# Attention heads by pairs, with the own-token projections as fp32 matmuls in two column tiles and the sample's part on VectorE

### What is the reference?

```
u = rms_norm(h, g_pre)
z = u @ w_in                      # qa ka va za qr kr vr zr ga gb
# attention: 3 groups x 8 heads of 128, windows (128,1) (512,4) (2048,16), ALiBi
ya = mix(dilated_attention(qa, ka, va)) * silu(za)
# retention: 8 heads of 256, decay gamma_h
yr = norm(retention(qr, kr, vr)) * g_ret * silu(zr)
merged = sigmoid(ga) * (ya @ w_a_out) + sigmoid(gb) * (yr @ w_r_out)
h = h + rms_norm(merged @ w_o, g_post)
h = h + sigmoid(h @ w_ple_gate) * (p @ w_ple_proj)
```

### What was edited?

- Heads go by pairs. A `qk` block now holds two k-tiles of both heads (1024 columns), a `vz` block four k-tiles of both heads (512 columns); `qr` blocks hold 1024 columns in the same way.
- `qk`, `vz` and `qr` blocks are no longer split. Each k-tile is multiplied in fp32 for the 64 own tokens twice, once with output partitions 0 to 63 (first head) and once with 64 to 127 (second head).
- The sample token's row of these projections is made by VectorE: a multiply and add of each block by one scalar per partition, summed over partitions on TensorE by matmuls against ones.
- Scores, softmax, transposes and values are done once for a pair, on 128 rows.
- The ring has seven slots instead of five, and the order of blocks is new: the next pair's `qk` blocks (after the last pair, `qr` blocks) lie between `k` and `v` blocks.
- Of the 21 cache copies, three are issued for each pair, and nine in the retention part.

```diff
-SLOTS = 5
+SLOTS = 7
...
-    out = []
-    for h in range(H):
-        out += [("qk", 4 * h + j) for j in range(4)]
-        out += [(k, h) for k in ("k0", "k1", "v0", "v1")]
-        if h % 2 == 0:
-            out += [("vz", 2 * h + j) for j in range(4)]
-    for i in range(4):
-        out += [("qr", 4 * i + j) for j in range(4)]
-        out += [("kvc", b) for b in KVC_AFTER_QR[i]]
+    out = [("qk", i) for i in range(8)]
+    for p in range(PAIRS):
+        a, b = 2 * p, 2 * p + 1
+        later = [("qk", 8 * p + 8 + i) for i in range(8)] if p < PAIRS - 1 else [("qr", i) for i in range(8)]
+        out += [("k0", a), ("k1", a)] + [("vz", 4 * p + i) for i in range(4)]
+        out += [("k0", b), ("k1", b)] + later[0:3]
+        out += [("v0", a), ("v1", a)] + later[3:6]
+        out += [("v0", b)] + later[6:8] + [("v1", b)]
+    out += [("qr", i) for i in range(8, 12)] + [("kvc", 0)] + [("qr", i) for i in range(12, 16)] + [("kvc", b) for b in range(1, 4)]
...
-SPLIT_KINDS = ("qk", "k0", "v0", "vz", "qr", "kvc", "zr", "ga", "gb", "a", "r", "o", "gate")
+SPLIT_KINDS = ("k0", "v0", "kvc", "zr", "ga", "gb", "a", "r", "o", "gate")
 SPLIT = [b for b in BLOCKS if b[0] in SPLIT_KINDS]
 DIRECT = [b for b in BLOCKS if b[0] not in SPLIT_KINDS]
+TILED = [b for b in BLOCKS if b[0] in ("qk", "vz", "qr")]
...
+                if last in tiled_no:
+                    sp.wait_ge(s_fma, tiled_no[last] + 1)
...
+        def both_heads(kind, i, bank, n_k, width):
+
+            w = block_in((kind, i)).rearrange("p (k c) -> p k c", k=n_k)
+            per_group = KD // n_k
+            for kk in range(n_k):
+                k = n_k * (i % per_group) + kk
+                for s in range(2):
+                    mm = pe.matmul(ps[s * OWN:(s + 1) * OWN, bank, 0:width], u_near[:, k, OWN:2 * OWN], w[:, kk, s * width:(s + 1) * width],
+                                   start=(k == 0), stop=(k == KD - 1))
+            mm.then_inc(s_wused, 1)
+
+        def wide(kind, i):
+            both_heads(kind, i, 0, 2, CG)
+
+        def vz(i):
+            both_heads("vz", i, 0, 4, 2 * P)
+
+        def sample_columns(acc, bank, n):
+
+            for j in range(n):
+                mm = pe.matmul(ps[:, bank, 400 + j:401 + j], acc[:, j * P:(j + 1) * P], ones[:, 0:1], start=True, stop=True)
+            return mm
+
+        def sample_wide(n):
+            pe.wait_ge(*multiplied(*(("qk", 8 * n + 7) if n < PAIRS else ("qr", 8 * (n - PAIRS) + 7))))
+            sample_columns(acc_q, 1, 8).then_inc(s_scq, 1)
+
+        def sample_vz(p):
+            pe.wait_ge(*multiplied("vz", 4 * p + 3))
+            sample_columns(acc_v, 3, 4).then_inc(s_scv, 1)
...
+        def scores(p):
+            pe.wait_ge(s_kev, 2 * p + 2)
+            pe.wait_ge(s_owna, p + 1)
+            if p:
+                pe.wait_ge(s_vn, p)
+                pe.wait_ge(s_oev, p)
+            for s in range(2):
+                pe.matmul(ps[s * OWN:(s + 1) * OWN, 5, 0:T], q_t[:, 0, s * OWN:(s + 1) * OWN], k_t[:, s, 0:T], start=True, stop=True)
+            for s in range(2):
+                pe.matmul(ps[s * OWN:(s + 1) * OWN, 6, 0:NG1], q_t[:, 1, s * OWN:(s + 1) * OWN], k_t[:, s, K1:K1 + NG1], start=True, stop=True)
+            pe.matmul(ps[:, 6, NG1:NG1 + ROWS].rearrange("p (s c) -> p s c", s=2), q_t[:, 2, :], k2_t[:, :, 0:OWN], start=True, stop=True).then_inc(s_sc, 1)
...
+        for i in range(8):
+            if i % 2 == 0:
+                mean_squares(i // 2)
+            wide("qk", i)
+        for p in range(PAIRS):
+            a, b = 2 * p, 2 * p + 1
+            later = [("qk", 8 * p + 8 + i) for i in range(8)] if p < PAIRS - 1 else [("qr", i) for i in range(8)]
+            if p:
+                pe.wait_ge(s_vev, 2 * p - 1)
+            all_columns(("k0", a), 1)
+            if p == 0:
                 norm_columns()
-                pe.wait_ge(s_c, 16 * 5)
-            pe.wait_ge(s_qkn, h + 1)
-            turn_rows(qk_n, s_tqk)
-            if h:
-                near_value_rows(h - 1)
-                pe.wait_ge(s_vev, h)
-            all_columns(("v0", h), 3)
-            if h % 2:
-                pe.wait_ge(s_owna, h + 1)
-                turn_rows(vz_n, s_tvz)
-            if h:
-                probs(h - 1)
-            near_columns(("v1", h), ps[:, 3, 256:256 + NG1 + 1])
-            if h:
-                values(h - 1)
-            if h % 2 == 0:
-                pe.wait_ge(s_owna, h + 1)
-                split_columns(ps[0:NC, 0, :], "vz", 2 * h, 4, own_parts)
+            else:
+                value_rows(p - 1)
+            near_columns(("k1", a), ps[:, 1, 256:256 + NG1 + 1])
+            sample_wide(p)
+            turn_wide(p)
+            if p:
+                values(p - 1)
+            pe.wait_ge(s_owna, p + 1)
+            for i in range(4):
+                vz(4 * p + i)
+            if p:
+                pe.wait_ge(s_vev, 2 * p)
+            all_columns(("k0", b), 3)
+            pe.wait_ge(s_vzn, p + 1)
+            turn_rows(vz_n, 2, s_tvz)
+            near_columns(("k1", b), ps[:, 3, 256:256 + NG1 + 1])
+            sample_vz(p)
+            pe.wait_ge(s_vzt, p + 1)
+            for blk in later[0:3]:
+                wide(*blk)
+            pe.wait_ge(s_kev, 2 * p + 1)
+            all_columns(("v0", a), 1)
+            scores(p)
+            near_columns(("v1", a), ps[:, 1, 256:256 + NG1 + 1])
+            for blk in later[3:6]:
+                wide(*blk)
+            all_columns(("v0", b), 3)
+            probs(p)
+            for blk in later[6:8]:
+                wide(*blk)
+            near_columns(("v1", b), ps[:, 3, 256:256 + NG1 + 1])
...
+        value_rows(PAIRS - 1)
+        turn_wide(PAIRS)
+        sample_wide(PAIRS)
+        values(PAIRS - 1)
+        pe.wait_ge(s_qr, 1)
+        for i in range(8, 12):
+            wide("qr", i)
         head_kv(0)
-        quad(("qr", 2))
-        probs(H - 1)
+        for i in range(12, 16):
+            wide("qr", i)
         head_kv(1)
-        values(H - 1)
-        quad(("qr", 3))
-        turn_ret_q(0)
-        turn_ret_q(1)
+        turn_wide(PAIRS + 1)
+        sample_wide(PAIRS + 1)
         head_kv(2)
-        turn_ret_q(2)
-        turn_ret_q(3)
         head_kv(3)
-        pe.wait_ge(s_qr, 4)
+        pe.wait_ge(s_qr, 2)
+        pe.wait_ge(s_qrs, 2)
...
+        def times_sample(kind, i):
+            n_k = 4 if kind == "vz" else 2
+            acc = acc_v if kind == "vz" else acc_q
+            group, j = divmod(i, KD // n_k)
+            if kind == "qr":
+                group += PAIRS
+            w = slot((kind, i)).rearrange("p (k c) -> p k c", k=n_k)
+            dve.wait_ge(*loaded((kind, i)))
+            if j == 0 and group:
+                dve.wait_ge(s_scv if kind == "vz" else s_scq, group)
+            for kk in range(n_k):
+                k = n_k * j + kk
+                u_k = u_near[:, k, NG1:NG1 + 1]
+                if k == 0:
+                    dve.tensor_scalar(acc[:], w[:, kk, :], u_k, None, ALU.mult)
+                else:
+                    dve.scalar_tensor_tensor(out=acc[:], in0=w[:, kk, :], scalar=u_k, in1=acc[:], op0=ALU.mult, op1=ALU.add)
+                if kk < n_k - 1:
+                    dve.drain()
+            dve.drain().then_inc(s_fma, 1)
...
+        for p in range(PAIRS):
+            later = [("qk", 8 * p + 8 + i) for i in range(8)] if p < PAIRS - 1 else [("qr", i) for i in range(8)]
+            split_until(split_end(("k0", 2 * p + 1)))
+            keys(p, 0)
+            if p:
+                out(p - 1)
+            for i in range(4):
+                times_sample("vz", 4 * p + i)
+            if p == 0:
                 dve.wait_ge(s_x2, 32)
                 dve.scalar_tensor_tensor(out=u_s, in0=u_s, scalar=rs_s, in1=g_bc[:], op0=ALU.mult, op1=ALU.mult)
                 dve.drain().then_inc(s_us, 1)
-            if h == 2:
-                dve.memset(region_z[:], 0.0)
-                dve.drain().then_inc(s_us, 1)
-            split_until(split_end(("v0", h)))
-            dve.wait_ge(*used("k1", h))
-            if h >= 2:
-                dve.wait_ge(s_sc, h - 1)
-                dve.wait_ge(s_kvst[s], 16 * 6 * (h // 2))
-            dve.tensor_tensor(k_t[:, s, 0:256], ps[:, 1, 0:256], rstd0[:, 0:256], ALU.mult)
-            dve.tensor_tensor(k_t[:, s, 256:T + 1], ps[:, 2, 0:T - 255], rstd0[:, 256:T + 1], ALU.mult)
-            dve.tensor_tensor(k_t[:, s, K1:K1 + NG1 + 1], ps[:, 1, 256:256 + NG1 + 1], rstd0[:, A1:T + 1], ALU.mult)
-            dve.drain().then_inc(s_kev, 1)
-            split_until(split_end(("v0", h)) + PARTS)
-            if h % 2:
-                dve.wait_ge(s_tvz, h // 2 + 1)
-                if h >= 2:
-                    for slot_no in range(2):
-                        dve.wait_ge(s_kvst[slot_no], 16 * 6 * (h // 2))
-                turned_vz = ps[:, 0, 0:4 * NC].rearrange("p (h n c) -> p h n c", h=2, n=2)
-                dve.tensor_copy(v2_t, turned_vz[:, :, 0, :])
```

(146 more changed lines are left out.)

395 lines of the change are left out of this document (186 added, 209 removed).

### Where does the old version spend its time?

One profiled execution on the slowest core, in us unless ns is written; L12 is line 12 of the kernel. 1 busy time (PEld: TensorE's weight loads), 2 busy tenths in 40 slices (PEclk: granted clock), 3 DMA queues, 4 the chain that ended last, 5 costly groups with the idle time before them and its releaser, 6 DMA issues.

```text
span 1234.9 us, 18325 instructions; the slowest of 8 cores (1204.8 to 1234.9 us)
## 1 busy us (share of the span) xinstructions
PE 1104.6 (89%) x5850; PEld 771.3 (62%) x5850; DVE 717.0 (58%) x1252; ACT 564.7 (46%) x961; POOL 72.7 (6%) x118
## 2 busy tenths in 40 slices
PE   3889976999589968999999889999999999989886
PEld 1676966597559865966699665445555555455453
DVE  5727432834173517377558864417655554899786
ACT  5527321723162316365410453307655432778775
POOL 3200300002000300020000000000000000100001
PEclk9999997999889988999999979999999999999999
DMA  6999399939994988577557676506667989999983
GB/s 216 297 236 319 103 195 259 304 112 178 257 322 140 185 227 309 177 249 254 192 194 284 226 285 256 195 17 220 215 208 273 346 304 288 327 342 316 334 312 113
DMA packets 41677, 295.96 MB, mean 240 GB/s; under 512 B 5545, under 2 KB 5569, under 8 KB 9181
## 3 DMA queue, kind: packets, MB, share of 16 engines
q1 hardware_dynamic: 36384, 253.78, 62.0%
q0 software_dynamic: 5200, 41.01, 13.3%
HBM read 290.27 MB, written 26.48 MB: 256 GB/s over the span
## 4 chain that ended last, share of the span: by engine, by line
PE 61%; DMA 14%; DVE 13%; ACT 4%; issue 3%; DVEq 2%; another core or an unknown queue 2%; ACTq 1%; POOL 0%; SPq 0%; POOLq 0%
DMA weight_blocks<-w_main 14%; DVE weight_parts L916 10%; PE ps L361 9%; PE ps L362 9%; PE ps L363 9%; PE ps L598 5%; PE ps L492 5%; PE ps L609 4%; PE ps L348 4%; PE ps L347 4%; PE ps L484 3%; ACT weight_parts L705 3%; PE ps L334 2%; PE ps L586 1%
## 5 line engine op out<-in xcount | busy, mean ns | idle before, releaser
L916 DVE TENSOR_TENSOR weight_parts<-weight_blocks,weight_parts 128x512 fp32r<-128x512 f32 x752 | 515.7, 702 | 291.9 <-ACT weight_parts L705 284.8
L705 ACT ACTIVATE weight_parts<-weight_blocks 128x512 fp32r<-128x512 f32 x752 | 464.3, 630 | 435.1 <-DMA weight_blocks<-w_main 163.7
L361 PE MATMUL ps<-weight_parts,stationary_u_yr_h 128*65 128x512 f32 x384 | 157.5, 410 | 22.8 <-DVE weight_parts L916 20.5
L362 PE MATMUL ps<-weight_parts,stationary_u_yr_h 128*65 128x512 f32 x384 | 155.1, 404 | 0.0
L363 PE MATMUL ps<-weight_parts,stationary_u_yr_h 128*65 128x512 f32 x384 | 154.2, 402 | 0.0
L348 PE MATMUL ps<-scaled_input_high,weight_parts 128*128 128x258 f32 x512 | 137.3, 288 | 0.0
L347 PE MATMUL ps<-scaled_input_high,weight_parts 128*128 128x256 f32 x512 | 136.6, 287 | 0.0
L347 PEld LDWEIGHTS ps<-scaled_input_high,weight_parts 128*128 128x128 f32 x512 | 99.9, 195 | 0.0
L348 PEld LDWEIGHTS ps<-scaled_input_high,weight_parts 128*128 128x128 f32 x512 | 99.5, 194 | 0.0
L347 PE MATMUL ps<-scaled_input_low,weight_parts 128*128 128x256 f32 x256 | 75.5, 295 | 25.4 <-DVE weight_parts L916 25.4
L361 PEld LDWEIGHTS ps<-weight_parts,stationary_u_yr_h 128*65 128x65 f32 x384 | 53.5, 139 | 69.8 <-issue 39.2
(11 more groups left out here) (237 smaller groups left out, 1234.0 us busy)
## 6 DMA issues: line engine op xcount, KB each, us to landing
weight_blocks<-w_main SPq DMA_DIRECT2D x234, 1024.0 KB, 7.4
_then_absorbed_then_tail<-x_t SPq DMA_DIRECT2D x4, 1026.0 KB, 8.7
weight_blocks<-w_kvc SPq DMA_DIRECT2D x4, 1024.0 KB, 6.7
es_then_rows_then_states<-x_n POOLq DMA_DIRECT2D x4, 1024.0 KB, 9.3
es_then_rows_then_states<-cache POOLq DMA_DIRECT2D x3, 1024.0 KB, 9.2
new<-cache POOLq DMA_DIRECT2D x3, 1016.0 KB, 43.0
es_then_rows_then_states<-state POOLq DMA_DIRECT2D x1, 2048.0 KB, 8.2
rs_out<-es_then_rows_then_states POOLq DMA_DIRECT2D x4, 512.0 KB, 4.2
```

The lines of the kernel that those rows point to most:

```text
L361: pe.matmul(out, stat(1, k), hi, start=(k == 0), stop=False)
L362: pe.matmul(out, stat(0, k), hi, start=False, stop=False)
L705: act.activation(parts[:, 0, p % PARTS, :], slot(b)[:, (p % 4) * CG:(p % 4 + 1) * CG], ACT.Copy).then_inc(s_hi, 1)
L916: dve.tensor_tensor(parts[:, 1, p % PARTS, :], slot(SPLIT[p // 4])[:, (p % 4) * CG:(p % 4 + 1) * CG], parts[:, 0, p % PARTS, :].bitcast(F3 ...
```

### How fast was the old version?

| | |
|---|---|
| time, median of 3 runs (lowest to highest) | 1246.18 us (1242.87 to 1289.91) |
| span of the profiled execution, slowest core | 1234.9 us |
| spans of the 8 cores | 1204.8 to 1234.9 us |
| PE busy | 1104.6 us, 89% |
| DVE busy | 717.0 us, 58% |
| ACT busy | 564.7 us, 46% |
| HBM read, written | 290.27 MB, 26.48 MB |
| chain that ended last | PE 61%, DMA 14%, DVE 13%, ACT 4% |

### Faster or slower?

The edit saved 5.6% of the run time.

The changed kernel took 1174.65 us (median of 3 runs, 1174.51 to 1175.87) where the kernel before took 1246.18 us: a ratio of 0.9443 with a 95% interval of 0.9415 to 0.9471, 70 us or 5.6% less. The profiled execution spans 1172.5 us on its slowest core, 62.4 us under the span before.

The account below looks back on a forecast made before the run. TensorE was taken to set the attention part's order, with idle time. Three pairs (81 us) and the stretch behind them (about 30), less some 7 for later copies, gave 104 us less: 1142 us, 8 times in 10 between 1105 and 1205.

Parts of the forecast that it names:

- TensorE's time as the gain: Attention part: TensorE's cheaper work and shorter waits bring a pair of heads from 127 to about 100 us.
- the cheaper projections: Own-token projections of a pair: 48 fp32 matmuls with two column tiles side by side take 22 us instead of 33.
- score and value steps done once a pair: Attention pairs: score, probability and value steps once for both heads save some 4 us a pair.
- less idle time: Attention pairs: spread projection blocks and half of the copies gone leave TensorE idle 7 to 10 us instead of 19.
- The first pair: Start of the attention part: the first pair starts behind eight projection blocks and gives nothing.
- The later copies: Retention part: the nine copies of cache rows moved there cost some 7 us.
- The column tiles: Projections of a pair: two tiles side by side take 22 us; one after the other they would take 43.
- VectorE's new list: Attention pairs: the sample's products, about 32 us a pair, replace dropped splits on VectorE and fit beside TensorE.
- the stretch behind the pairs: The 102 us after the last pair keep 8 of 16 query blocks, and cheaper ones: about 30 us saved.
- The three pairs: Attention pairs after the first: at about 100 us each they give 81 us together.

Follow-up runs that it names:

- a near copy of the changed kernel: The changed kernel with all matmuls of the first head ahead of all of the second in each weight block; 1182.46 us, ratio 0.9401 to the kernel before.

### Why the prediction's total held and its reasons mostly did not

**The main cause.** Some 50 of the 70 us come from the copies of cache rows. With nothing changed but their places (12 of the 21 beside the heads, nine in the retention part) the kernel before took 1190.36 us beside 1241.89 us, a ratio of 0.9592; the whole change gave 0.940 on the same chip (1173.67 us). That is about 51 of 75 us. With all copies put back beside the pairs, the changed kernel took 1216.31 us beside 1235.47 us: 19 us for pairs, column tiles, sample on VectorE, seven blocks and the new order together. On the slowest cores a pair of heads of the kernel before took 127.5 us with six copies and 108.9 with three, and 104.8 us with none on most cores.

The copies act through the weight loads beside them. The median load hardly tells, the slowest does (loads of 1 MB issued from 165 to 430 us, us from issue to landing, one core of each run):

```
                                         median   slowest
kernel before, six copies a pair           9.4      49.6
kernel before, three copies a pair         9.1      33.5
kernel before, none                        8.3      15.3
changed kernel, six copies a pair          9.7      42.6
changed kernel, three copies a pair        9.7      31.3
changed kernel, none                       8.1      15.1
```

**The step that failed: TensorE's time as the gain.** The forecast put 11 us a pair on the cheaper projections, 4 on score and value steps done once a pair, and 9 to 12 on less idle time, where the copies were only one of two contributions. Busy PE time fell by 12 us a pair, near the forecast of 15. But the idle time stayed at 16 us where 7 to 10 were forecast, so a pair took 113.0 us and not 100. The forecast asked what the copies would no longer delay, and not what three of them would still delay. With three copies a pair it is one wait: TensorE stands for the value rows that ScalarE keeps only after it has split the second head's `k0` block, and that block comes late. Without the twelve copies (their cache rows are then not written) the same kernel needs 91.6 us a pair with no idle time, against 113.0 us with them on the slowest core, so three copies cost that pair 21 us. The 16 us of wait are most of it; behind it the value steps run at a granted clock of 0.50, and PE is busy for 95.6 us instead of 91.4. The price varies: over all cores and two chips the changed kernel's pairs took 99.2 to 113.6 us, 8 to 22 us more than without copies. TensorE's saving is real all the same. With no copies beside them, the pairs of both kernels are 13 us apart, 104.8 against 91.6 us.

**What the profile before could have told.** Its 19 us of idle time a pair stood in the forecast, but not what set them. ScalarE had waited 40.8 us for weight blocks in the window of one pair, while a copy took 36.0 us to land. TensorE's own waits there, of which the two longest are shown, add up to 19.2 us, and three of the four are for VectorE, which works on what ScalarE has split. With only the copies moved, the first is gone and the second is down to 2.4 us. For the kernel before, in the window of 256 to 403 us, waits and DMA issues:

```profile
ACT weight_parts L705 <- DMA weight_blocks<-w_main: 40.8, 2, 21.5
...
PE ps L347 <- DVE weight_parts L916: 8.2, 1, 8.2
...
PE ps L418 <- DVEq L976: 7.2, 1, 7.2
```

```profile
weight_blocks<-w_main SPq DMA_DIRECT2D x22, 1024.0 KB, 8.3
kv_out<-_then_absorbed_then_tail POOLq DMA_DIRECT2D x13, 32.5 KB, 11.2
new<-cache POOLq DMA_DIRECT2D x6, 36.0
```

The Trainium skill states the ground in DMA: Bandwidth & Descriptors, section SWDGE vs HWDGE vs iDMA, under Issuing engines are not separate DMA queues: transfers of all issuing engines run on the same 16 DMA engines and interleave. The runs agree in that copies issued by GpSimd delay blocks issued by SyncE: the slowest weight load took 49.6 us to land with six copies a pair and 15.3 with none.

**The first pair.** The forecast had it give nothing. That was wrong: it ends 14.7 us later. Its copies are about half of that: the changed kernel's first pair ends at 158.6 to 161.9 us with them and at 151.0 to 154.5 us without, after 139.7 to 146.5 before. For the other half the likely reason, not tested, is that eight projection blocks now lie ahead of it while VectorE prepares the input and multiplies each block by the sample as well.

**The later copies.** Seven us were put down for the nine copies in the retention part. They cost nothing that shows: from the first absorbed weights to the end the kernel before took 601.2 to 605.1 us on its cores, with the nine copies there and nothing else changed 602.0 to 609.7 (1.7 us more on the mean of the cores), and the changed kernel 599.0 to 603.9.

**What was right.** The column tiles run side by side (twelve matmuls in 5.37 us or 0.44 us each, where one alone takes about 0.9 by its two passes), VectorE's new list fits, and the stretch behind the pairs gave 29.7 us where 30 were forecast. TensorE is busy for 70.4 us of that stretch's 72, so there its saved time counts in full. The three pairs gave 43.7 us where 81 were forecast, and the total came out 33 us above the forecast of 1142 us. That it lies inside the range of 1105 to 1205 us is owed to the width of the range and in part to luck: moving the copies gave about 51 us by itself, far more than its place in the sum, and stood in for saved TensorE time that the remaining copies hid.

**What stays open.** What the two tiles side by side are worth in the time of the kernel was not isolated: putting the heads' matmuls apart within a block left the passes in pairs. Nor was anything else of the 19 to 24 us that are not the copies': dropped splits, seven blocks and the new order were not run one by one. And with ScalarE's split of `k0` moved behind the value rows the absorbed weights began earlier (18 us on the mean, against a near copy of the changed kernel on the same chip), but the kernel took 1182.73 us, at granted clocks of 0.81 on four cores in a later stretch. The cause of that clock is not known, so what this order is worth isn't either.

### What carries over to other kernels?

Where the engine that sets the pace has idle time, find out which transfer it waits for before adding up what a cheaper computation saves: about 51 us lay in moving nine copies, which needed no new tiling. A bulk copy costs by what runs beside it: in the attention part, where six copies a pair met the weight stream at a DMA share of 0.82, taking three of them away gave about 51 us in all, and in the retention part, at 0.58 to 0.63 (690 to 960 us of the kernel before), nine cost next to nothing. The same copies can cost a changed stage more: three a pair cost the kernel before up to 4 us of a pair of 105, and the changed one 8 to 22 us of one of 92. So the copies have to be placed anew after each speed-up. A median of landing times hides such a cost (9.4 us with six copies, 8.3 with none); look at the slowest load (49.6 and 15.3 us).

### What did the runs show of the hardware that was not expected?

- Passes of two column tiles run side by side even when four passes of one stand ahead of four of the other in the program: 24 passes of 512 columns took 5.42 us against 5.37 us in alternation. With eight of each in a row, 64 passes of 256 columns took 8.38 us against 7.13. The Trainium skill says of matmuls in TensorE: Matmul & The Clock Gate, section Part 3: Packing small matmuls, that they keep strict program order in start and end; in this trace, if each pair of passes is read as one of each tile, passes of the second tile start beside earlier ones of the first, so the measurement decides. The records don't name the tile; the doubled pace of 24 passes in 5.42 us speaks for that reading.
- In one execution of one kernel the granted clock of the same stretch (690 to 800 us) was 0.81 on cores 0, 1, 4 and 5 and 1.00 on cores 2, 3, 6 and 7. From the absorbed weights to the end the four slower ones needed 623.5 to 645.2 us, the others 600.1 to 604.5.
- Where TensorE waited less its granted clock was higher: the kernel before with only its copies moved had 0.976 to 0.986 on its cores, against 0.959 to 0.969 with the copies in their old places. The changed kernel, whose waits are long, had 0.943 to 0.954, and 0.88 to 0.91 in its pairs, where the rows of its wait show 0.50.
